# One hybrid decoder layer on 8 cores: the gate's units for the stick-breaking branch moved among the convolved keys and values, with temporary and early load slots

### What does this kernel compute?

```python
h = rms_norm(x, norm1_g)
gdn_qkv, z, a, b, sb_qkv, mem_q, gate_logits = split(h @ w_in)      # w_in is 1024 x 8200
gq, gk, gv = split(silu(causal_dwconv(gdn_qkv, conv_w)))            # A: gated DeltaNet
o_gdn = rms_norm(gated_delta_rule_chunked(l2norm(gq), l2norm(gk), gv, g, beta)) * silu(z)
o_sb  = stick_breaking_attention(rms_norm(sq), rms_norm(sk), sv)    # B
o_mem = softmax(qm @ km.T * scale) @ vm                             # C: keys, values from rms_norm(mem)
g_gdn, g_sb, g_mem = split(sigmoid(gate_logits))
x = x + (g_gdn * (o_gdn @ w_br_gdn) + g_sb * (o_sb @ w_br_sb) + g_mem * (o_mem @ w_br_mem)) @ w_o
x = x + square(relu(rms_norm(x) @ w_up)) @ w_down
```

### What was edited?

The four units of gate_sb no longer fill gaps between pieces of sbk and sbv: they join those of gate_mem and q among the pieces of gdnk and gdnv, three own units ahead of each half instead of two. Pieces of z take some of the places that they left. The slots change too. The blocks of mixers become slots of their own, one free after the scores of stick-breaking (sb_scored) and one after the memory branch (o_mem), earlier than the other three. Three temporary slots lie in buffers that aren't in use yet, and hold units only until the step that needs the buffer. Some steps between the pieces are placed anew, and the row product own_rows is split off from own_gram, so ScalarE no longer waits for it.

```diff
         self.context_stage("sbk", 512, H, 0)
         self.context_stage("sbv", 512, TT, 0)
         self.own_stage("gate_mem", 2, KT, 4)
+        self.own_stage("gate_sb", 2, KT, 5)
         self.own_stage("q", 2, KT, 4)
-        self.own_stage("gate_sb", 2, KT, 5)
         self.own_stage("z", 4, KT, 5, parts=2)
...
-        self.weave(["gdnk", "gdnv"], ["gate_mem", "q"], 2, 2)
+        self.weave(["gdnk", "gdnv"], ["gate_mem", "gate_sb", "q"], 2, 3)
...
     step("spread_masks")
-    dense(3)
+    dense(4)
     step("q_conv")
     dense(3)
     step("q_silu")
-    dense(3)
+    dense(4)
     step("q_sums")
     step("q_norms")
     dense_to("gdnk")
     step("conv_taps", 0)
-    dense(6)
+    dense(7)
     step("conv_taps", 2)
     dense(3)
+    step("q_scale")
+    dense(1)
     step("silu", 0)
-    step("q_scale")
     dense(4)
     step("gdn_gram", 0)
...
     dense_to("gdnv")
-    step("gdn_bb")
+    step("gdn_min")
     pieces = {name: iter([plan.pieces[n] for n in plan.pieces_of(name)])
-              for name in ("sbk", "sbv", "gate_sb", "z", "gate_gdn", "br_sb", "br_mem")}
+              for name in ("sbk", "sbv", "z", "gate_gdn", "br_sb", "br_mem")}
     def fill(*names):
         for name in names:
             place_piece(next(pieces[name]))
-    fill("sbk")
+    fill("sbk", "sbk")
+    step("gdn_bb")
+    fill("sbk", "sbk")
     step("gdn_lower", 0)
     step("gdn_lower", 1)
     step("block_parts")
-    fill("sbk", "sbk", "sbk", "sbk", "sbk")
+    fill("sbk")
     step("own_gram")
-    fill("sbk", "sbk")
+    step("own_rows")
+    fill("sbk", "sbk", "sbk")
     step("solve_rows")
     fill("sbk", "sbk")
     step("mem_scores")
-    fill("gate_sb")
-    fill("sbk")
+    fill("z", "sbk")
     step("mem_norm")
     step("solve", 0)
     step("gdn_kT", 0)
-    fill("sbk", "gate_sb", "sbk")
+    fill("sbk", "sbk")
     step("mem_T")
     fill("sbk", "sbk")
     step("mem_out")
-    fill("sbk", "gate_sb")
+    fill("sbk", "z")
     step("conv_taps", H)
-    fill("gate_sb", "sbv")
+    fill("sbv")
     step("sbk_sums")
     step("conv_taps", H + 2)
-    fill("sbv", "sbv", "z")
+    fill("sbv", "sbv")
     step("sbk_sums_T")
     step("gdn_kT", 1)
     fill("sbv", "sbv")
     step("sbk_norms")
     step("silu", 1)
-    fill("sbv", "z", "sbv")
+    fill("sbv", "sbv")
     step("gdn_kT", 2)
     step("sb_scores")
...
-        MIXED = MIXER_ROWS * UW // UNIT
         SERIES_ROWS = [0, 4, 14]
-        SLOTS = RING + LATE + MIXED + len(SERIES_ROWS)
-        slot_ap = [ring[:, i, :] for i in range(RING)] + [late_ring[:, i, :] for i in range(LATE)] + \
-            [mixers[:, i * UNIT:(i + 1) * UNIT] for i in range(MIXED)] + \
-            [slab_G[:, r:r + UNIT // UW, :].rearrange("p a n -> p (a n)") for r in SERIES_ROWS]
+        flat = lambda rows: rows.rearrange("p a n -> p (a n)")
+        passed_on = lambda *path: sum(st[0] == "dense" for st in TIMELINE[:TIMELINE.index(path)])
+        values_done = [n + 1 for n in plan.pieces_of("sbv")][TT - 1::TT]
+        keys_out = plan.pieces_of("sbk")[-TT]
+        slots = []
+
+        def slot(ap, free=0, after=None, until=len(PIECES), signal=None):
+
+            slots.append(dict(ap=ap, free=free, after=after, until=until, signal=len(slots) if signal is None else signal))
+
+        for i in range(RING):
+            slot(ring[:, i, :])
+        for i in range(LATE):
+            n = values_done[min(i, len(values_done) - 1)]
+            slot(late_ring[:, i, :], n, ("piece_done", n))
+        for r in (0, 4, 14):
+            slot(flat(rows_of(r, r + 4)), passed_on("sb_out", H - 1) + 1, ("o_sb", 1))
+        slot(flat(rows_of(10, 14)), passed_on("sb_scores") + 1, ("sb_scored", 2))
+        slot(flat(rows_of(18, 22)), passed_on("mem_out") + 1, ("o_mem", 1))
+        for r in SERIES_ROWS:
+            slot(flat(slab_G[:, r:r + 4, :]), passed_on("inv_Z", 0) + 1, ("inv_Z", 2))
+        n_signals = len(slots)
+        slot(flat(rows_of(10, 14)), passed_on("norm", MT, N_NORM) + 1, ("norm_ss", N_NORM), keys_out, RING + LATE)
+        slot(flat(slab_G[:, 4:8, :]), passed_on("norm_rows") + 1, ("norm_diag", 1), passed_on("solve_rows"), RING + LATE + 1)
+        slot(flat(rows_of(4, 8)), passed_on("memk_T", MT - 1) + 1, ("head_ready", MT), keys_out, RING + LATE + 2)
...
-        values_done = [n + 1 for n in plan.pieces_of("sbv")][TT - 1::TT]
-        late_done = values_done + values_done[-1:] * (LATE - len(values_done))
-        mixers_done = sum(st[0] == "dense" for st in TIMELINE[:TIMELINE.index(("sb_out", H - 1))]) + 1
-        series_done = sum(st[0] == "dense" for st in TIMELINE[:TIMELINE.index(("inv_Z", 0))]) + 1
-        slot_free = [0] * RING + late_done + [mixers_done] * MIXED + [series_done] * len(SERIES_ROWS)
-        slot_after = [None] * RING + [("piece_done", n) for n in late_done] + [("o_sb", 1)] * MIXED + \
-            [("inv_Z", 2)] * len(SERIES_ROWS)
-        loads_of = [0] * SLOTS
+        loads_of = [0] * n_signals
         for u, unit in enumerate(UNITS):
-            s = min(range(SLOTS), key=lambda i: (slot_free[i], i))
-            unit["slot"], unit["after"] = s, slot_after[s]
-            slot_free[s] = unit["done"]
-            slot_after[s] = ("low", unit["split"]) if "split" in unit else ("piece_done", unit["done"])
-            loads_of[s] += 1
-            unit["landed"] = 16 * loads_of[s]
+            i, place = min(((i, v) for i, v in enumerate(slots) if unit["done"] <= v["until"]), key=lambda v: (v[1]["free"], v[0]))
+            unit["slot"], unit["after"] = i, place["after"]
+            place["free"] = unit["done"]
+            place["after"] = ("low", unit["split"]) if "split" in unit else ("piece_done", unit["done"])
+            loads_of[place["signal"]] += 1
+            unit["landed"] = 16 * loads_of[place["signal"]]
...
-                if p["bank"] == 5 and p["first"]:
+                if stage == "z" and p["first"]:
...
-                    pe.wait_ge(S["decay_made"], 3)
+                    wait_emptied(pe, "gate_sb")
...
                     pe.wait_ge(S["g_pair_factors"], 1)
+                    pe.wait_ge(S["g_own_rows"], 1)
                     pe.wait_ge(S["spread_made"], len(spread))
...
                 elif what == "own_gram":
-                    act.wait_ge(S["g_own_rows"], 1)
+                    act.wait_ge(S["own_gram"], 1)
...
-                elif what == "own_gram":
+                elif what == "own_rows":
                     r = half_rows(1)
                     dve.memset(g_kd[TT - 1][r, :, CHUNK:], 0.0)
...
-                    dve.wait_ge(S["own_gram"], 1)
+                    dve.wait_ge(S["g_pair_factors"], 1)
```

More of the change, by code:

```diff
@@ L480, in unit_ap @@
             cols_n = UNITS[u]["cols"]
-            return slot_ap[slot_of[u]][:, 0:cols_n].rearrange("p (t n) -> p t n", t=kts)
+            return slots[slot_of[u]]["ap"][:, 0:cols_n].rearrange("p (t n) -> p t n", t=kts)
         names = """high low piece_done first_half_landed params_landed ident_landed consts_landed x_own_landed stored
@@ L496, in hybrid_layer_core @@
         n_landed = [ctx.enter_context(nc.semaphore(f"norm_source_landed{i}")) for i in range(N_NORM)]
-        landed = [ctx.enter_context(nc.semaphore(f"landed{i}")) for i in range(SLOTS)]
+        signals = [ctx.enter_context(nc.semaphore(f"landed{i}")) for i in range(n_signals)]
+        landed = [signals[v["signal"]] for v in slots]
         bank_free = [ctx.enter_context(nc.semaphore(f"bank_free{i}")) for i in range(6)]
@@ L608, in load @@
                     sp.wait_ge(S[signal], value)
-                sp.dma_start(slot_ap[s][:, 0:unit["cols"]], stream[u, :, 0:unit["cols"]]).then_inc(landed[s], 16)
+                sp.dma_start(slots[s]["ap"][:, 0:unit["cols"]], stream[u, :, 0:unit["cols"]]).then_inc(landed[s], 16)
             def load_half(c, signal):
-                sp.dma_start(slot_ap[0][:, c], stream[0, :, c]).then_inc(signal, 16)
+                sp.dma_start(slots[0]["ap"][:, c], stream[0, :, c]).then_inc(signal, 16)
             def load_norm(n):
@@ L1103, in high_part @@
                     act.wait_ge(S["piece_done"], HALVES[n - SPLIT]["done"])
-                high, raw = w_hi[:, n % SPLIT, :], slot_ap[slot_of[u]][:, h["col"]:h["col"] + HALF]
+                high, raw = w_hi[:, n % SPLIT, :], slots[slot_of[u]]["ap"][:, h["col"]:h["col"] + HALF]
                 if stage == "ab":
@@ L1269, in _ @@
                        .then_inc(S["o_mem"], 1)
-                elif what == "gdn_gc":
+                elif what == "gdn_min":
                     for k in range(2):
@@ L1416, in low_part @@
                 h = HALVES[n]
-                raw = slot_ap[slot_of[h["unit"]]][:, h["col"]:h["col"] + HALF]
+                raw = slots[slot_of[h["unit"]]]["ap"][:, h["col"]:h["col"] + HALF]
                 high, low = w_hi[:, n % SPLIT, :], w_lo[:, n % SPLIT, :]
```

### Where does the old version spend its time?

How to read it: one execution, slowest core, us unless ns; L and a number is a source line. 1 busy time by engine, 2 the same in 40 slices (tenths; PEclk the granted TensorE clock), 3 DMA queues, 4 the chain that set the end, 5 groups by cost and what they waited for, 6 DMA issues and landing times.

```text
span 367.7 us, 4821 instructions; the slowest of 8 cores (359.8 to 367.7 us)
## 1 busy us (share of the span) xinstructions
PE 321.4 (87%) x1952; PEld 198.6 (54%) x1952; DVE 166.1 (45%) x380; ACT 114.1 (31%) x219; POOL 12.5 (3%) x11
## 2 busy tenths in 40 slices
PE   6699799959989969699999999999868999976664
PEld 6487558715548748495667777984422333312211
DVE  0676483040795978747457481366651110100100
ACT  1869436230424024233535764310010010100000
POOL 0000000200000041100000002000000000000000
PEclk9999899969999998979999999999999999999999
DMA  7999623098588302007297365509999999999992
GB/s 208 297 321 307 224 73 114 5 300 275 219 286 285 118 0 72 42 2 240 102 316 257 115 236 203 250 2 303 314 335 348 341 342 351 343 345 344 325 381 72
DMA packets 12582, 82.87 MB, mean 225 GB/s; under 512 B 1552, under 2 KB 1680, under 8 KB 3216
## 3 DMA queue, kind: packets, MB, share of 16 engines
q1 hardware_dynamic: 12560, 82.57, 66.5%
HBM read 82.30 MB, written 0.26 MB: 225 GB/s over the span
## 4 chain that ended last, share of the span: by engine, by line
PE 55%; DMA 22%; DVE 11%; ACT 8%; issue 3%; DVEq 0%; ACTq 0%
DMA late_ring<-in_stream 9%; PE dense L753 9%; DMA slab_G<-in_stream 9%; PE dense L674 7%; PE dense L676 6%; PE dense L675 6%; PE mixer L753 6%; DMA ring<-in_stream 4%; PE mixer L769 3%; ACT w_hi L1112 3%; PE mixer L722 2%; DVE w_lo L1432 2%; PE mixer L951 2%; ACT mixers L1173 2%; PE mixer L783 1%
## 5 line engine op out<-in xcount | busy, mean ns | idle before, releaser
L1432 DVE SCALAR_TENSOR_TENSOR w_lo<-ring,small,w_hi 128x512 fp32r<-128x512 f32 x48 | 33.9, 749 | 57.1 <-ACT w_hi L1112 57.0
L674 PE MATMUL dense<-hT,w_hi 128*128 128x512 f32 x96 | 41.0, 427 | 3.7 <-DVE mixers L1361 2.9
L675 PE MATMUL dense<-hT,w_hi 128*128 128x512 f32 x96 | 38.3, 399 | 0.0
L676 PE MATMUL dense<-hT,w_lo 128*128 128x512 f32 x96 | 38.3, 399 | 0.0
L753 PE MATMUL mixer<-ring,h_own 128*64 128x512 f32 (+1 forms) x128 | 28.6, 578 | 6.4 <-DMA ring<-in_stream 6.4
L1112 ACT ACTIVATE w_hi<-ring,small 128x512 fp32r<-128x512 f32 x48 | 32.0, 719 | 6.6 <-PE dense L676 6.2
L674 PEld LDWEIGHTS dense<-hT,w_hi 128*128 128x128 f32 x96 | 18.6, 194 | 14.5 <-issue 7.4
L676 PEld LDWEIGHTS dense<-hT,w_lo 128*128 128x128 f32 x96 | 18.6, 193 | 4.2
L675 PEld LDWEIGHTS dense<-hT,w_hi 128*128 128x128 f32 x96 | 18.7, 195 | 3.9 <-issue 0.5
L753 PEld LDWEIGHTS mixer<-ring,h_own 128*64 128x64 f32 x128 | 8.4, 141 | 21.3 <-issue 12.4
L674 PE MATMUL dense<-w_hi,memT 128*128 128x512 f32 x32 | 13.8, 432 | 6.0 <-DVE w_lo L1432 6.0
(11 more groups left out here) (289 smaller groups left out, 512.0 us busy)
## 6 DMA issues: line engine op xcount, KB each, us to landing
ring<-in_stream SPq DMA_DIRECT2D x39, 1024.0 KB, 7.5
late_ring<-in_stream SPq DMA_DIRECT2D x18, 1024.0 KB, 30.0
mixers<-in_stream SPq DMA_DIRECT2D x10, 1024.0 KB, 22.0
slab_G<-in_stream SPq DMA_DIRECT2D x6, 1024.0 KB, 28.5
slab_G<-in_x SPq DMA_DIRECT2D x4, 512.0 KB, 15.5
ring<-in_stream SPq DMA_DIRECT2D x3, 512.0 KB, 9.5
slab_G<-in_mem SPq DMA_DIRECT2D x2, 512.0 KB, 6.4
const<-in_consts SPq DMA_DIRECT2D x1, 584.0 KB, 19.7
```

Source lines behind the costliest of these rows:

```text
L674: pe.matmul(dst, lhs[0], rhs[0], start=first, stop=False)
L675: pe.matmul(dst, lhs[0], rhs[1], start=False, stop=False)
L676: return pe.matmul(dst, lhs[1], rhs[0], start=False, stop=last)
L1432: ins = dve.scalar_tensor_tensor(out=low[:, c], in0=raw[:, c], scalar=gain_of(h["stage"])[:, h["k0"] + k:h["k0"] + k + 1], in1=high[:, c]. ...
```

### What were the times without the change?

| | before |
|---|---|
| median time of 3 runs | 371.17 us |
| profiled execution, time | 369.55 us |
| its span, slowest core (core 7) | 367.7 us |
| spans of the 8 cores | 359.8 to 367.7 us |
| PE busy in the span | 321.4 us (87%) |
| DVE, ACT busy | 166.1 us (45%), 114.1 us (31%) |
| weight units issued after 246 us (mixers 10, slab_G 6, ring 8, late_ring 12) | 36 |

### What did the forecast say?

From the end of the stick-breaking output on, the weight stream was taken to bound the kernel. 371.2 us less 6.1 us in the tail and 6 us before it gave 359 us, range 354.5 to 365 us (8 chances in 10).

### Did it help?

Faster: a run takes 3.5% less time than it did.

The changed kernel took 357 to 359 us where the kernel before took 369.6 to 371.2 us: a ratio of 0.965, 95% interval 0.961 to 0.969. Executions in which one die had a lower granted clock and took longer are left out of every comparison (1 of 4 of the changed kernel here, at 370 us, and 4 of its 6 in a second series on another chip, at 366 to 367 us, where the kernel before had 1 of 11). In that second series the ratio was 0.967 (0.962 to 0.971). The profiled execution took 358.64 us, its slowest core (core 1) 356.8 us.

What follows compares the result with a forecast made beforehand.

Steps and rivals of the forecast that it cites:

- The tail, two loads shorter: After the stick-breaking output: two early slots leave 34 units to load instead of 36, at about 3.06 us each: minus 6.1 us.
- The point before the tail, 6 us earlier: End of the stick-breaking output: 7 us of waits gone, less about 1 us, moves it from 246 to near 240 us.
- 1 us for new waits: Before the end of the stick-breaking output: less filler in a stretch brings new waits of about 1 us.
- a slow clock that goes away: Before the end of the stick-breaking output: the slow clock after a stall goes, counted within the 7 us.
- the four moved units: gate_sb's units: 7.5 us leave 156 to 246 us and come in earlier, filling part of 6.3 us of PE waits.
- 3.4 us ahead of the solve rows: PE's wait before the solve rows, part of the 6.3 us that the extra matmuls were to fill in part.
- 2.9 us for a bank: Earlier stretch where PE waited: a bank wait, part of the 6.3 us that the extra matmuls were to fill in part.
- The prediction's own terms for the order: Moving gate_sb's units: extra matmuls fill part of 6.3 us of waits; less filler later costs about 1 us.
- The waits for the ring, 6.4 us: Earlier stretch where PE waited: the temporary slots should end 6.4 us of waits for units in the ring.
- TensorE's room in the tail: After the stick-breaking output: PE has about 10 us idle, 6 us are taken, so perhaps a little is lost.
- The way to the other side: Lost filler after 156 us and held-back keys (3.8 us per two units) give about 373 us; slower by over 0.2%: 0.05.

### Why was the prediction right, and which step missed?

The prediction was 359 us, 354.5 to 365 us, from 371.2 us less 6.1 us in the tail (from the end of the stick-breaking output on) and 6 us ahead of it. Measured were 357 to 359 us.

**The cause.** The new load slots bring the gain, all of it as far as can be measured. With the new slots and the old order the kernel took 354.2 to 357.0 us, a ratio of 0.966 (0.962 to 0.970) to the kernel before; the whole change had 0.967 (0.962 to 0.971) in the same series, so about 2 us for the order, either way, can't be excluded. The new order with the old slots made it slower, a ratio of 1.014. Both kinds of slots count: the whole change without the three temporary slots took 368.2 and 369.2 us, and with the two early slots opened late 362.8 and 364.7 us, where the kernel before took 368.3 to 370.3 us.

**The tail, two loads shorter: right where the clock was full.** The forecast was that from the stick-breaking output on the stream of weights sets the end, and that two slots filled earlier save two loads of 3.06 us, 6.1 us. In a profile of the changed kernel in which every core kept a mean granted clock of 0.97 or more, the mean tail was 112.2 us for 118.2 us before: 6.0 us. With the two slots opened late again, and nothing else undone, it was 118.7 us. Between two kernels run on one chip, both with the new order and no temporary slots, the two early slots alone took it from 117.7 to 111.5 us. The mean rate of a core over 40 us of the tail was 339 to 347 GB/s. The Trainium skill, "HBM Reference", section "Specifications (TRN2)", gives about 358 GB/s as the share of a core when both cores of a pair load; the trace lies 3 to 5% below it.

**The point before the tail, 6 us earlier: about right in size (7.1 us in the mean of the 8 cores).** The forecast counted 7 us of waits, 6.4 us of them for units in the ring, and took off 1 us for new waits. The rest of the 7 us, 0.6 us, stood for a slow clock that goes away and for the four moved units, which were to fill part of 6.3 us of idle time: 3.4 us ahead of the solve rows (L951, the matmuls that begin the DeltaNet solve) and 2.9 us for a bank. The step that failed is the first of these two: the wait ahead of the solve rows was not filled but grew, from 3.4 to 4.9 us. The 2.9 us for a bank did go. With the slots but the old order the end of the stick-breaking output lies at 233.8 us (mean of cores 0 to 3), with the new order as well at 234.2 us on the same cores, no earlier. So the order added nothing:

- The moved units stand ahead of the solve rows in TensorE's order, and that is 7.5 us more work. The idle time there fell only from 7.5 to 5.8 us (core 3), since the wait ahead of the solve rows stayed: 4.9 us for 4.2 us with the old order. The solve rows began 5.7 us later (mean of cores 0 to 3: 151.2 us for 145.5 us). This wait is the end of a VectorE chain (decay, lower triangle, blocks, row product) that starts from the convolved keys, and the last VectorE step on those keys started later too, at 113.3 us for 105.3 us on core 3. That the own units ahead of each half held the keys back is read from the profiles; some steps were placed anew in the same edit, and the two were not tried apart.
- The last 4 us of this wait don't hang on the blocks at all: their parts were ready at 147.27 us on core 3, and TensorE waited until 151.5 us for the row product, which VectorE ran behind the split of a weight unit. What an earlier place for it would bring was not tried.
- From the solve rows to the end of the stick-breaking output the path was 5.3 us shorter (83.0 us for 88.3 us), not 7.5 us, with a new wait of 1.3 us ahead of L864. The prediction had allowed 1 us for such waits.

Plus 5.7 and minus 5.3 us is nothing, or 0.4 us lost. The prediction's own terms for the order come to as little (at most 0.6 us won, 1 us lost), so the step that failed hardly touched its sum.

**The waits for the ring, 6.4 us: right, and worth more than themselves.** They ended with the temporary slots. The 6.4 us are those of core 7; the mean of the 8 cores was 4.7 us, while the mean point moved by 7.1 us. Most of the rest seems to lie in the clock, which the prediction had at 0.6 us together with the filled gaps. Between 50 and 112 us the granted clock was 0.94 on seven cores of the kernel before and 0.97 on one; with the temporary slots it was 1.00 on all, under either order. Core 7 of the kernel before waited 5.2 us up to 77.9 us, and in the stretch after it the granted clock was 0.58 (busy us of PE, PEld, DVE, ACT, POOL, then clock, DMA share, GB/s):

```profile
72.00:78.00 6.00, 0.83 (x6) 0.12 (x4) 2.28 (x7) 3.53 (x7) 0.00 (x0) 0.85 0.79 238
78.00:84.00 6.00, 6.00 (x16) 2.69 (x17) 2.09 (x9) 0.83 (x2) 0.00 (x0) 0.58 0.98 285
```

How many us this clock cost was not tried by itself.

**TensorE's room in the tail, about 10 us with 6 taken, "perhaps a little is lost": right only at full clock.** On core 7 of the kernel before, TensorE waited 12.3 us for loads in the tail, and on core 7 of the changed kernel at full clock 6.2 us. In the first profile of the changed kernel four cores ran the tail from 279 us on at a clock of 0.81; TensorE was busy all through, no load was waited for, and the tail took 117.4 to 118.8 us, as long as before. That execution took 358.6 us. How much of it is the clock is open: two other executions on that chip, in which no core fell below a mean of 0.96, took 357.1 and 357.4 us, so 1 to 2 us are likely; the 354.7 us of the second series come from another chip, on which the kernel before was 1 to 2 us faster as well.

**Luck in the sum.** The slowest cores of the two profiled executions don't show 6 and 6 us. The point came at 244.7 us before (core 7) and at 234.0 us after (core 1), 10.7 us earlier, and the tail went from 118.9 to 118.8 us. The points of the cores lay 5.6 us apart before and 3.1 us after. In the second series, at full clock, the slowest core had both: a point 7.6 us earlier and a tail about 7 us shorter. So in the first series a point that came earlier than forecast paid for a tail that the clock kept long.

**The way to the other side** was that the kernel becomes slower by lost filler and held-back keys. Both effects were there, a new wait of 1.3 us and solve rows 5.7 us later, but the matmuls gone behind the solve rows paid for them. With the old slots the new order did make the kernel slower, by 1.4%, and there the waits for the ring grew from 4.7 to 8.0 us in the mean.

### What carries over to other kernels?

When a kernel ends in a stretch that its weight stream sets, count the units still to load when that stretch begins: each buffer that falls idle earlier was worth one load here, about 3 us, as long as the queue had room to fill it and TensorE had time left in that stretch. Filler moved toward an idle gap gained nothing here, as it stood ahead of the chain at whose end the gap lies, and the gap moved along. Look at what ends such a gap last: here it was one VectorE product queued behind other work. When a change has two parts, run each alone: here one of them was worth nothing, and neither the time nor the prediction's sum told that.

### What did the runs show of the hardware that was not expected?

- TensorE's granted clock was 0.81 from 279 us to the end on cores 0, 1, 4 and 5, while cores 2, 3, 6 and 7 kept about 1.00 in the same execution. In others one pair of neighbours was lower: cores 0 and 1 at a mean of 0.936 over the whole span, or cores 2 and 3 at 0.94. In the first profile of the new slots with the old order it was all four cores of one die, 4 to 7, at a mean of 0.904. The Trainium skill, "TensorE: Matmul & The Clock Gate", section "Part 1: The HAM clock gate", tells of a peak-current limiter that takes a whole die to 13/16 of full clock. The level agrees with 0.81; that it takes the whole die agrees with the last of these executions, and not with the others, in which it took pairs of cores.
- A matmul of the tail (L770, from late_ring, after 279 us) took a mean of 701 ns on core 1 and 595 to 602 ns on core 7. At that lower clock the tail took 117.4 to 118.8 us, about the 118.2 us that it took before the change, when the stream set it; so two fewer loads to wait for left such a core nothing to gain.
- All cores run the same program, yet the waits for ring units in one execution of the kernel before ranged from 2.9 to 6.4 us over the 8 cores (mean 4.7 us).
